# Order of the first and last blocks in a two-layer trunk: output products, set-up and per-quarter weight waits

### Which function is being tuned?

```python
def rmsnorm(x, g):
    xf = x.astype(jnp.float32)
    y = xf * lax.rsqrt(jnp.mean(xf * xf, axis=-1, keepdims=True) + EPS)
    return (y * g.astype(jnp.float32)).astype(x.dtype)

# gla_chunked: S_t = diag(a_t) S_{t-1} + k_t^T v_t, o_t = q_t S_t, chunk by chunk
def gla_mixer(h, s0, w_in, w_a_up, b_a_up, g_onorm, w_out):
    q, k, v, gate, a_low = jnp.split(h @ w_in, ..., axis=-1)
    log_a = jax.nn.log_sigmoid(a_low @ w_a_up + b_a_up) / GLA_GATE_TAU
    o, s_new = gla_chunked(q * GLA_DK ** -0.5, k, v, log_a, s0, chunk)
    o = rmsnorm(o, g_onorm).reshape(bsz, t, GLA_VW) * jax.nn.silu(gate)
    return o @ w_out, s_new

def cmlp_mixer(h, w_in, ln_g, ln_b, w_spatial, b_spatial, w_out):
    u, v, gate = jnp.split(h @ w_in, 3, axis=-1)
    v = layernorm(v, ln_g, ln_b)
    mixed = jnp.einsum('gts,bnsgd->bntgd', w_spatial * mask, vg) + b_spatial
    z = u * mixed.reshape(bsz, t, CMLP_WIDTH) * jax.nn.silu(gate)
    return z @ w_out, v

def trunk(x, ...):
    x = x + gla_mixer(rmsnorm(x, norm_g[0]), ...)[0]
    x = x + cmlp_mixer(rmsnorm(x, norm_g[1]), ...)[0]
    return rmsnorm(x, norm_final), ...
```

### What was edited?

In the prologue the first users of a weight block wait for one quarter ahead of the matmuls that read it, where they waited for all four before; the norm sum of block 1 stands inside the first product. On VectorE one scan and one cast change places with the set-up of the spatial weights. The scores and turned keys of block 3 come earlier, its state update comes ahead of the output product of block 1, the output product of block 2 is moved into stage 4, and the turning of its input comes ahead of block 3's attention output. At the end, the output product of block 15 is moved behind the mixing of block 16, with its residual add and squares behind too; both last norm sums follow the last product. The last block is scaled by the final norm's weights on GpSimd and then by the reciprocal root in two halves on VectorE, each stored by a queue of its own; its squares go to another buffer.

```diff
--- before.py
+++ after.py
@@ -323,6 +323,7 @@
     mix_pe, mixc_dve, z_pool = sem("mix_pe"), sem("mixc_dve"), sem("z_pool")
     y_pe, x2_dve, sqy_act, addy_pool = sem("y_pe"), sem("x2_dve"), sem("sqy_act"), sem("addy_pool")
     ry_pe, frs_act, yo_dve = sem("ry_pe"), sem("frs_act"), sem("yo_dve")
+    xg_pool, y_last = sem("xg_pool"), sem("y_last")
     lnr_pool = sem("lnr_pool")
 
     ring, bank_of, holder = list(range(8)), {}, [None] * 8
@@ -416,14 +417,18 @@
 
     @block.tensor
     def _(pe):
-        def rows(ps, hT, w3):
-            for kt in range(8):
+        def rows(ps, hT, w3, fetched=None, span=range(8)):
+            for kt in span:
+                if fetched is not None and kt % 2 == 0:
+                    pe.wait_ge(*casted_A(4 * fetched + kt // 2))
                 done = pe.matmul(ps[:, 0:512], lhsT=hT[:, kt, :], rhs=w3[:, kt, :], start=(kt == 0), stop=(kt == 7))
             return done
 
-        def columns(ps, hT, w3):
+        def columns(ps, hT, w3, fetched=None):
             for n in range(4):
                 for kt in range(8):
+                    if fetched is not None and n == 0 and kt % 2 == 0:
+                        pe.wait_ge(*casted_A(4 * fetched + kt // 2))
                     done = pe.matmul(ps[:, n * 128:(n + 1) * 128], lhsT=w3[:, kt, n * 128:(n + 1) * 128], rhs=hT[:, kt, :],
                                      start=(kt == 0), stop=(kt == 7))
             return done
@@ -495,27 +500,24 @@
 
         def gla_v(t, j):
             ps = fresh(pe, "v", (t, j))
-            if t == 0:
-                weights_A(j)
-            rows(ps, hT_buf(t), w_in_A[2 + j]).then_inc(v_pe[j], 1)
+            if t == 0 and j == 0:
+                rows(ps, hT_buf(0), w_in_A[2], 0, range(6))
+                h_rsum(1)
+                rows(ps, hT_buf(0), w_in_A[2], 0, range(6, 8)).then_inc(v_pe[0], 1)
+                return
+            rows(ps, hT_buf(t), w_in_A[2 + j], j if t == 0 else None).then_inc(v_pe[j], 1)
 
         def gla_g(t, j):
             ps = fresh(pe, "g", (t, j))
-            if t == 0:
-                weights_A(4 + j)
-            rows(ps, hT_buf(t), w_in_A[4 + j]).then_inc(g_pe[j], 1)
+            rows(ps, hT_buf(t), w_in_A[4 + j], 4 + j if t == 0 else None).then_inc(g_pe[j], 1)
 
         def gla_q(t):
             ps = fresh(pe, "q", t)
-            if t == 0:
-                weights_A(2)
-            columns(ps, hT_buf(t), w_q).then_inc(q_pe, 1)
+            columns(ps, hT_buf(t), w_q, 2 if t == 0 else None).then_inc(q_pe, 1)
 
         def gla_k(t):
             ps = fresh(pe, "k", t)
-            if t == 0:
-                weights_A(3)
-            columns(ps, hT_buf(t), w_k).then_inc(k_pe, 1)
+            columns(ps, hT_buf(t), w_k, 3 if t == 0 else None).then_inc(k_pe, 1)
 
         def gla_scores(t):
             ps = fresh(pe, "sc", t)
@@ -660,7 +662,7 @@
                 for k in range(8):
                     if k % 4 == 0:
                         pe.wait_ge(sqy_act, 2 * t + k // 4 + 1)
-                    done = pe.matmul(ps[:, 0:128], lhsT=onesD, rhs=sqy[:, k * 128:(k + 1) * 128], start=(k == 0), stop=(k == 7))
+                    done = pe.matmul(ps[:, 0:128], lhsT=onesD, rhs=sqh[:, k * 128:(k + 1) * 128], start=(k == 0), stop=(k == 7))
                 done.then_inc(ry_pe, 1)
                 return
             pe.wait_ge(addy_pool, 3 * t + 3)
@@ -669,7 +671,6 @@
         h_rsum(0)
         gla_alow(0)
         gla_gate_up(0)
-        h_rsum(1)
         gla_v(0, 0)
         gla_alow(1)
         h_rsum(2)
@@ -721,19 +722,17 @@
         gla_g(3, 1)
         gla_alow(4)
         gla_v(4, 0)
-        gla_v(4, 1)
-        gla_gate_up(4)
         gla_scores(3)
         gla_kdec(3)
+        gla_gate_up(4)
+        gla_v(4, 1)
         gla_o(2)
         gla_ogT(1)
+        gla_S(3)
         gla_out(1, 0)
         gla_out(1, 1)
+        gla_ogT(2)
         gla_o(3)
-        gla_S(3)
-        gla_ogT(2)
-        gla_out(2, 0)
-        gla_out(2, 1)
         for s in range(NPRO, NT):
             if s > NPRO:
                 gla_alow(s)
@@ -747,6 +746,9 @@
             h_rsum(s + 1)
             gla_g(s, 0)
             gla_g(s, 1)
+            if s == NPRO:
+                gla_out(2, 0)
+                gla_out(2, 1)
             if not by_dma(s - 1):
                 gla_ogT(s - 1)
             if s == S1 + 1:
@@ -780,27 +782,28 @@
         mlp_u(0, 1)
         gla_out(NT - 1, 0)
         gla_out(NT - 1, 1)
-        for s in range(1, NT + 2):
-            if s - 1 < NT:
-                mlp_mix(s - 1)
-            if s < NT:
-                mlp_v(s, 0)
-                mlp_v(s, 1)
+        for s in range(1, NT):
+            mlp_mix(s - 1)
+            mlp_v(s, 0)
+            mlp_v(s, 1)
             if s + 1 < NT:
                 h_rsum(NT + s + 1)
             if s >= 2:
                 y_rsum(s - 2)
-            if s < NT:
-                mlp_g(s, 0)
-            if s - 1 < NT:
+            mlp_g(s, 0)
+            if s < NT - 1:
                 mlp_y(s - 1, 0)
-            if s < NT:
-                mlp_g(s, 1)
-            if s - 1 < NT:
+            mlp_g(s, 1)
+            if s < NT - 1:
                 mlp_y(s - 1, 1)
-            if s < NT:
-                mlp_u(s, 0)
-                mlp_u(s, 1)
+            mlp_u(s, 0)
+            mlp_u(s, 1)
+        mlp_mix(NT - 1)
+        for t in (NT - 2, NT - 1):
+            mlp_y(t, 0)
+            mlp_y(t, 1)
+        y_rsum(NT - 2)
+        y_rsum(NT - 1)
 
     @block.sync
     def _(sp):
@@ -890,9 +893,11 @@
             if t + 5 < NT:
                 load_x1(t + 5)
             sp.wait_ge(yo_dve, t + 1)
-            sp.dma_start(out=y_d[t * 128:(t + 1) * 128, :], in_=flat(yo[t % 2])).then_inc(y_out[t % 2], 16)
+            n = 512 if t == NT - 1 else D
+            sp.dma_start(out=y_d[t * 128:(t + 1) * 128, 0:n], in_=flat(yo[t % 2])[:, 0:n]).then_inc(y_out[t % 2], 16)
         sp.wait_ge(y_out[0], 16 * ((NT + 1) // 2))
         sp.wait_ge(y_out[1], 16 * (NT // 2))
+        sp.wait_ge(y_last, 16)
         sp.wait_ge(vs_out, 16)
         sp.wait_ge(stp_out, 16)
         for i in range(NSB):
@@ -1051,9 +1056,12 @@
 
         def y_square(t, j):
             act.wait_ge(x2_dve, 2 * t + j + 1)
-            if t > 0:
+            if t == NT - 1:
+                act.wait_ge(rsum_pe, NT + t)
+            elif t > 0:
                 act.wait_ge(ry_pe, t)
-            act.activation(out=four(sqy[:, half(j)]), in_=xhalf(xB(t), j), func=AF.Square).then_inc(sqy_act, 1)
+            dst = sqh if t == NT - 1 else sqy
+            act.activation(out=four(dst[:, half(j)]), in_=xhalf(xB(t), j), func=AF.Square).then_inc(sqy_act, 1)
 
         def y_rs(t):
             act.wait_ge(ry_pe, t + 1)
@@ -1154,24 +1162,28 @@
         mlp_gate(0, 1)
         h_square(NT + 2)
         exp_table(NT - NPRO + 2)
-        for s in range(1, NT + 2):
+        for s in range(1, NT):
             if s + 1 < NT:
                 h_rs(NT + s + 1)
             if s >= 2:
                 y_rs(s - 2)
-            if s < NT:
-                mlp_ws(s)
-                mlp_gate(s, 0)
-            if s - 1 < NT:
+            mlp_ws(s)
+            mlp_gate(s, 0)
+            if s < NT - 1:
                 y_square(s - 1, 0)
-            if s < NT:
-                mlp_gate(s, 1)
-            if s - 1 < NT:
+            mlp_gate(s, 1)
+            if s < NT - 1:
                 y_square(s - 1, 1)
-            if s < NT:
-                exp_table(NT - NPRO + 2 + s)
+            exp_table(NT - NPRO + 2 + s)
             if s + 2 < NT:
                 h_square(NT + s + 2)
+        for t in (NT - 2, NT - 1):
+            y_square(t, 0)
+            y_square(t, 1)
+        y_rs(NT - 2)
+        y_rs(NT - 1)
+        act.wait_ge(yo_dve, NT + 1)
+        act.dma_start(out=y_d[(NT - 1) * 128:NT * 128, 512:D], in_=flat(yo[(NT - 1) % 2])[:, 512:D]).then_inc(y_last, 16)
 
     @block.vector
     def _(dve):
@@ -1427,6 +1439,12 @@
             dve.wait_ge(frs_act, 2 * t + 2)
             if t >= 2:
                 dve.wait_ge(y_out[p], 16 * (t // 2))
+            if t == NT - 1:
+                for j in range(2):
+                    dve.wait_ge(xg_pool, j + 1)
+                    dve.tensor_tensor(out=xhalf(yo[p], j), in0=xhalf(yo[p], j),
+                                      in1=frsb[p].unsqueeze(1).to_broadcast([128, 4, 128]), op=ALU.mult).then_inc(yo_dve, 1)
+                return
             for k in range(8):
                 done = dve.scalar_tensor_tensor(out=yo[p][:, k, :], in0=xB(t)[:, k, :], scalar=vecT[:, 26 + k:27 + k],
                                                 in1=frsb[p], op0=ALU.mult, op1=ALU.mult)
@@ -1446,12 +1464,12 @@
         gla_scan(1)
         gla_alow(2)
         h_scale(3)
+        gla_alow(3)
         cast_A(7)
-        gla_alow(3)
         gla_scan(2)
-        gla_scan(3)
         init_ident()
         setup_ws(0)
+        gla_scan(3)
         cast_A(11)
         setup_ws(1)
         setup_ws(2)
```

(62 more changed lines are left out.)

### What does the profiler show before the change?

How to read it: one execution, slowest core, us unless ns; L and a number is a source line. 1 busy time by engine, 2 the same in 40 slices (tenths; PEclk the granted TensorE clock), 3 DMA queues, 4 the chain that set the end, 5 groups by cost and what they waited for, 6 DMA issues and landing times.

```text
span 627.9 us, 20190 instructions; the slowest of 8 cores (623.4 to 627.9 us)
## 1 busy us (share of the span) xinstructions
PE 580.6 (92%) x7334; PEld 460.6 (73%) x7370; DVE 423.5 (67%) x887; ACT 350.9 (56%) x704; POOL 265.9 (42%) x300
## 2 busy tenths in 40 slices
PE   0879887999999999999999899999999999999975
PEld 0437546777666777768777788888888888888875
DVE  3764847677766677574667877777777777777753
ACT  3562566568766667863666535555555555555441
POOL 2462923133132333343455325555555555555540
PEclk9998999999999999999999999999999999999997
DMA  8984645555777776287579940022222222220001
GB/s 236 329 276 154 202 141 195 158 181 171 219 191 221 149 190 163 85 152 152 67 139 216 241 150 36 6 74 79 82 80 81 81 69 71 68 69 37 36 35 68
DMA packets 33840, 83.96 MB, mean 134 GB/s; under 512 B 11344, under 2 KB 11984, under 8 KB 33744
## 3 DMA queue, kind: packets, MB, share of 16 engines
q1 hardware_dynamic: 20256, 71.84, 35.4%
q0 software_dynamic: 4608, 8.39, 9.7%
q10 hardware_dynamic: 8880, 2.44, 3.0%
HBM read 62.22 MB, written 26.74 MB: 142 GB/s over the span
## 4 chain that ended last, share of the span: by engine, by line
PE 82%; DVE 7%; issue 4%; ACT 3%; DMA 2%; ACTq 0%; POOLq 0%; DVEq 0%; POOL 0%
PE ps L427 46%; PE ps L421 24%; DMA main<-waug_rows 2%; PE ps L581 1%; PE ps L473 1%; PE ps L646 1%; ACT main L994 1%; PE ps L545 1%; PE ps L433 1%; PE ps L548 1%; PE ps L555 1%; PE ps L525 1%; PE ps L588 1%; DVE main L1319 1%; DVE main L1431 1%
## 5 line engine op out<-in xcount | busy, mean ns | idle before, releaser
L427 PE MATMUL ps<-main 128*128 128x128 bf16 x5440 | 316.3, 220 | 9.8 <-DVE main L1327 4.0
L427 PEld LDWEIGHTS ps<-main 128*128 128x128 bf16 x5440 | 308.7, 98 | 13.7 <-issue 10.8
L421 PE MATMUL ps<-main 128*128 128x512 bf16 x781 | 183.8, 385 | 3.9 <-issue 1.0
L421 PEld LDWEIGHTS ps<-main 128*128 128x128 bf16 x816 | 78.7, 99 | 86.4 <-issue 6.8
L1599 POOL TENSOR_TENSOR main<-main 128x512 f32<-128x512 f32 (+2 forms) x90 | 75.9, 844 | 61.3 <-ACT main L925 52.7
L1637 POOL TENSOR_TENSOR main<-main 128x512 f32<-128x512 f32 (+2 forms) x48 | 39.4, 820 | 108.2 <-ACT main L1056 103.6
L973 ACT ACTIVATE main<-ps 128x512 bf16<-128x512 f32 x34 | 20.1, 594 | 77.3 <-PE ps L421 76.0
L1611 POOL TENSOR_TENSOR main<-main 128x512 f32<-128x512 f32 x17 | 18.6, 1095 | 92.3 <-DVE main L1256 81.2
L931 ACT ACTIVATE main<-ps,main 128x128 f32<-128x128 f32 x34 | 12.4, 365 | 79.0 <-PE ps L473 77.3
L1417 DVE TENSOR_TENSOR main<-ps,main 128x512 f32<-128x512 f32 x34 | 23.4, 691 | 35.9 <-PE ps L427 35.9
L1256 DVE TENSOR_TENSOR_SCAN main<-main 128x512 f32<-128x512 f32 x17 | 21.4, 1256 | 35.9 <-ACT main L941 35.9
(11 more groups left out here) (116 smaller groups left out, 749.2 us busy)
## 6 DMA issues: line engine op xcount, KB each, us to landing
main<-w_gla SPq DMA_DIRECT2D x32, 512.0 KB, 7.6
main<-x SPq DMA_DIRECT2D x17, 512.0 KB, 6.9
y<-main SPq DMA_DIRECT2D x17, 512.0 KB, 5.3
main<-st SPq DMA_DIRECT2D x16, 512.0 KB, 4.7
x_kept<-main SPq DMA_DIRECT2D x16, 512.0 KB, 5.4
sts<-main SPq DMA_DIRECT2D x16, 512.0 KB, 4.1
main<-w_cmlp POOLq DMA_DIRECT2D x32, 256.0 KB, 8.7
main<-x_kept SPq DMA_DIRECT2D x16, 512.0 KB, 4.7
```

The lines of the kernel that those rows point to most:

```text
L421: done = pe.matmul(ps[:, 0:512], lhsT=hT[:, kt, :], rhs=w3[:, kt, :], start=(kt == 0), stop=(kt == 7))
L427: done = pe.matmul(ps[:, n * 128:(n + 1) * 128], lhsT=w3[:, kt, n * 128:(n + 1) * 128], rhs=hT[:, kt, :], start=(kt == 0), stop=(kt == 7))
```

### How fast was the old version?

| | before |
|---|---|
| median of 3 runs | 632.25 us |
| profiled execution | 629.4 us |
| span of its slowest core | 627.9 us |
| TensorE busy (matmul) | 580.6 us, 92% |
| VectorE / ScalarE / GpSimd busy | 423.5 / 350.9 / 265.9 us |
| chain that ended last | PE 82%, DVE 7%, issue 4%, ACT 3%, DMA 2% |

### What did the forecast say?

The prediction took TensorE's waits at the two ends of the span as what could be won, the steady middle keeping its work: end 6.3 us plus opening 6 us, 12.3 us off 632.25 us, so 620 us, range 614.5 to 625.5.

### What happened to the run time?

Faster: a run takes 1.2% less time than it did.

| | before | after |
|---|---|---|
| median | 632.46 us (4 runs) | 625.36 us (4 runs) |
| ratio | | 0.988 (95%: 0.984 to 0.992) |
| profiled execution | 629.4 us | 625.58 us |
| spans of its eight cores | 623.4 to 627.9 us | 616.6 to 624.0 us |
| mean of the eight spans | 626.0 us | 619.7 us |

By medians the change takes 7.1 us off. The columns are means over the eight cores of one profiled execution.

A forecast was written before the change was run, and what follows sets the result against it.

The forecast's parts named there:

- The end: From block 15's output product to the last store: filled wait, faster last product and shorter tail, 6.3 us off in all.
- Moving block 15's output product behind the last mixing: End of the last full stage: these 64 matmuls fill TensorE's 2.88 us wait and some before it, about 3.2 us off.
- The full clock for block 16's product: Last product: with TensorE kept busy its 64 matmuls run near 57 ns each instead of 98, 2.6 us off.
- The tail proper: Behind block 16's product: about as long, two short scalings, block 15's eight in their place, store on two queues, 0.5 us off.
- The clock term: At the end: block 16's 64 matmuls near 57 ns instead of 98 with TensorE kept busy, 2.6 us off.
- The opening: Start of the kernel up to the first output products: per-quarter waits, earlier spatial set-up and filled waits, 6 us off in all.
- The waits per quarter: Opening: six of the eight first matmuls run before the last cast; the next block's activations limit it, 1 us off.
- The set-up order: Opening: spatial set-up ahead of the scan removes the 2.37 us wait and part of the slow clock, 2 us and 0.7 us.
- The reordering ahead of stage 4: Waits of 0.98 and 2.27 us ahead of the two first output products mostly go behind other work, 2.3 us off.
- late weights: Opening: part of its gain can be taken back where weights are staged later than TensorE now wants them; no size given.

The follow-up runs named there:

- the entry order back: The kernel after, with the order from block 4's projections to the entry of stage 4 as before; 621.85 us, ratio 0.987 to the kernel before.

### Why the direction and the end were right, and the opening was not

**The main cause.** The kernel became faster through its end. With the end alone reworked the profiled execution took 623.2 us, against 629.4 before, and the stretch from the mixing of block 15 to the last instruction went from 35.2 us to 28.9 us in the mean of eight cores, while the middle did not move (481.7 us, before and with it); timed again, it had a ratio of 0.992 (0.988 to 0.996). With the opening alone reworked the kernel took 628.8 us against 630.7 us, a ratio of 0.997 (0.995 to 1.000). The times of the slowest core are less clear than the traces: by them the end alone is worth 3.5 us (626.1 against 629.6 us), the opening alone 1.9 us, and both 7.1 us. That the end gives nearly all rests on the traces, where the mean span of the eight cores fell by 6.3 us and the end by 6.4.

**The end, forecast at 6.3 us, measured 6.4 us.** Its terms were near too. Moving block 15's output product behind the last mixing was forecast to save 3.2 us: from the mixing of block 15 to that of block 16 it takes 11.27 us where it took 14.84, while the 4.5 us from there to block 16's product stayed as they were, so 3.6 us. The full clock for block 16's product was forecast at 2.6 us: its 64 matmuls take 3.73 us where they took 6.26, 2.5 us, and the granted clock rose from 0.61 to 1.00, from between the levels of 1.2 and 2.4 GHz to the upper one. Ahead of the slow stretch TensorE had waited 2.88 us; now it waits 0.36 us. The Trainium skill, "TensorE: Matmul & The Clock Gate", Part 1, has 128-wide matmuls start 106.7 ns apart at 1.2 GHz and 55.6 ns at 2.4 GHz; of the rows here, the 58 ns of after are near the faster of the two, and the 98 ns of before lie between them. The tail proper, behind block 16's product, was forecast at 0.5 us less: it is 9.3 us where it was 9.6. Without the scaling ahead on GpSimd and the split store the end takes 0.8 us longer, but block 15's scaling, now inside the tail, uses most of that up.

The clock term is not a sure one. On two cores of the kernel with the opening alone, the last product ran at full clock (3.73 us) behind the same 2.87 us wait, and on the other six it took 5.36 to 6.16 us. The tail of those two was still 33.5 us, only 1.6 us shorter than 35.1, because block 15's scaling of 2.18 us stood ahead of the last residual add on VectorE. With the reordered end the last product took 3.73 us on all eight cores in each of the six profiled executions that have it, and after the change the tail is even, 28.8 to 29.0 us.

**The opening, forecast at 6 us, is where the sum failed.** It had three terms.

The waits per quarter were forecast at 1 us, and won 1.5: from the low-rank gate product of block 0 to the norm sum of block 2 it takes 7.4 us in the mean where it took 8.9. The limit was named rightly: after the first eight matmuls TensorE waits 1.12 us on the slowest core for block 1's activations.

The set-up order was forecast at 2.7 us: the 2.37 us wait for the spatial set-up, and clock behind it. This was the most mis-sized step: the traces show nothing won. The first product that needs the set-up came up to 3 us earlier (41.6 us before; 39.7 us after, 38.4 to 39.4 us in other kernels with this part), much of it from the waits per quarter. But of VectorE's work ahead of the set-up only the scan was moved; it now stands, with a cast that stood there before too, between the first and the second piece. (The other cast only changed places with a small step ahead of the set-up.) The second piece took 4.3 us to come where it had taken 3.2. The wait was split, not removed: in the mean of eight cores 2.0 us on the first piece became 0.6 us on the first and 1.3 us on the second. From the norm sum of block 2 to the second piece it takes 22.1 us, where it took 21.7 us before, and 21.3 to 21.8 us in the four other kernels with this part. The clock did not come back reliably either: from 40 to 56 us it is 0.91 in the mean of eight cores before and 0.95 after, with 0.57 on the slowest core, and 0.87 to 0.93 in the four others.

The reordering ahead of stage 4 was forecast at 2.3 us. It wins nothing that lasts: with the order of before put back, the stretch from the first attention output product to the first sample state product takes 27.7 us, against 27.5 before and 27.1 after. The prediction looked at the waits ahead of the two output products, and at what other work could fill them; it did not look at what sets them. On core 4 VectorE's scaled heads of block 1 wait for ScalarE's root, which ended at 87.8 us before and 87.7 us after, and the heads end at 89.8 and 89.6 us. The waits of 1.49, 0.82, 0.98 and 2.27 us, 5.56 us in sum, became one of 3.10 us behind these heads, and smaller ones: 1.3 us went on this core, 0.4 us in the mean of the eight.

The rest went to the clock. Core 4 is one of only two on which the clock stayed up (26.0 us for the stretch). On the six others the granted clock fell behind the one long wait of 2.9 to 3.1 us: on core 1 it is 0.58 from 92 to 96 us, eight wide matmuls take 3.30 us, and the stretch takes 27.4 us, as before. In the three kernels with the whole new order the clock of this stretch is 0.94 on 21 of 24 cores and 1.00 on three; in the four profiled executions with the old order, whose four waits are of 0.8 to 2.3 us each, it is 0.94 on 5 of 32 cores and 1.00 on the rest. So the new order saves 1.6 us of waiting (5.6 to 4.0 us in the mean of eight cores) and on most cores pays for it in slow matmuls.

**And it was given back later, which the prediction named only as late weights.** It was not the weights: behind the entry of stage 4 no core of the kernel after waits for a weight. With output product 2 inside stage 4, the sync queue, which works in order, holds the keep of block 2 (the store of its result of layer 0) until its residual add is done, and with it the load of block 6 and the stores of the sample states. TensorE and ScalarE came earlier and the queue did not. Rows of the two kernels on core 7, first before:

```profile
121.76 0.39 SPq L814 DMA_DIRECT2D x_kept<-main  x1
122.24 0.38 SPq L810 DMA_DIRECT2D main<-x  x1
```

```profile
128.46 1.31 ACTq L1006 DMA_TRANSPOSE main<-main  x1
```

and after:

```profile
122.39 0.38 SPq L817 DMA_DIRECT2D x_kept<-main  x1
122.86 0.38 SPq L813 DMA_DIRECT2D main<-x  x1
```

```profile
125.11 1.43 ACTq L1011 DMA_TRANSPOSE main<-main  x1
```

```profile
132.75 3.73 PE L432 MATMUL ps<-main 128*128 128x128 bf16 x64 [1.94 <-DMA main<-main]
```

The transposed copy of block 4 was issued 6.2 us after the load of a block before, and 2.3 us after it now, into the traffic of that load and keep; the product that needs it starts 7.6 us after its issue, and TensorE waited 1.94 us for it. Seven of eight cores wait 0.15 to 1.94 us there; before, none. On the eight cores the copy takes 4.6 to 4.9 us to land before and 5.5 to 7.5 us after. With output product 2 put back ahead of stage 4 that wait is gone on all eight cores. With the whole old order put back it is gone too (0.1 us on one core), though TensorE is as early there as after, which shows the cause: the late product, and not the early TensorE. By the Trainium skill, "DMA: Bandwidth & Descriptors", Queues, rings and completion order, each of the 16 engines takes turns between the queues at packet granularity, so we read it that a copy from ScalarE's queue shares engines with the sync queue's transfers. The trace agrees as far as it shows shares: between 124 and 134 us on core 1 the sync queue's packets hold 61.9% of the engines' time and the transposing queue's 16.0%, and the copy takes 6.6 us to land on that core (4.8 us before).

This costs 0.8 us in the mean (stage 5 takes 19.5 us where it took 18.7). Another 1.3 us in the mean is lost just ahead of layer 1 (0.4 us come back right behind), and its cause is open (last section). Together the middle takes 483.5 us where it took 481.7. So of the 12.3 us forecast 7.1 came by the times and 6.3 in the mean span: the end in full, the opening's 1.6 us spent before the end began. The 625.4 us measured lie just inside the upper bound of the forecast, 625.5 us, and that is luck more than sizing: of the sum's two halves one did not come.

### What carries over to other kernels?

Work that doesn't depend on the last block belongs behind the last step that the last block's chain waits for: it fills the wait, and it kept the clock up for the product behind it (6.26 to 3.73 us here). Before counting a wait as won by a new order, follow it back to the instruction that ends it: where that one's time stays, the wait moves to whoever needs it next, and where several short waits become one long one, it can cost in clock what it saves in waiting (1.3 to 1.7 us on six of eight cores here). And a product that is moved later also moves the stores that wait for it, and all that stands behind them in the same queue.

### What had not been expected of the hardware

From the last low-rank gate product of layer 0 to the first mixing product of layer 1 every core of the kernel before takes 37.3 us. In the four kernels with the new order ahead of stage 4 (one of them with output product 2 put back), 20 of 32 cores take 38.4 us or more there, up to 42.5; in the four with the old order (before, the end alone twice, the entry order back) 1 of 32 does. The program is the same there. Mostly it is the clock behind one and the same wait. Core 1 before:

```profile
351.64 1.95 PE L427 MATMUL ps<-main 128*128 128x128 bf16 x32 [2.04 <-DVE main L1379]
```

and core 1 after:

```profile
354.62 3.44 PE L432 MATMUL ps<-main 128*128 128x128 bf16 x32 [2.04 <-DVE main L1391]
```

The same 2.04 us of waiting, then 61 ns a matmul in the one and 108 ns in the other. And on four of those 32 cores TensorE stops in the middle of one block of matmuls for 2.0 to 2.3 us with no wait in the program. Core 4 after:

```profile
336.12 2.06 PE L432 MATMUL ps<-main 128*128 128x128 bf16 x34 [0.38 <-DVE main L1339]
340.46 3.38 PE L432 MATMUL ps<-main 128*128 128x128 bf16 x30 [2.28 <-issue]
```

All four stop behind the same 34th of the 64 matmuls. The DMA records name a suspect. On these four cores a packet of 16384 bytes, on a queue whose kind is "instruction" (q8), starts within 0.3 us of the start of that 34th matmul; on the 60 other cores of the eight profiled executions the same packet starts 5.0 to 9.5 us ahead of it. So it looks as if TensorE's instructions came late there; this is read from the coincidence on these cores and not from an experiment, and why they were late is not shown. What carries an order of work at 90 us over to 340 us, and what decides how the clock comes out of the 2.04 us wait, was not tried and stays open.
